# A hybrid two-layer trunk: reordered work of the DeltaNet stage on VectorE, ScalarE and TensorE

### What does this kernel compute?

```python
def gdn_mixer(h, conv_buf, S0, w_in, conv_w, a_log, dt_bias, o_norm, w_out):
    proj = h @ w_in                      # q, k, v, z for 8 heads of 128, and a, b
    ...
    conv = jax.nn.silu(conv)             # causal convolution of 4 taps over q, k, v
    q = l2_normalize(conv[..., :HK].reshape(B, T, GDN_HEADS, GDN_DK)) * (GDN_DK ** -0.5)
    k = l2_normalize(conv[..., HK:2 * HK].reshape(B, T, GDN_HEADS, GDN_DK))
    v = conv[..., 2 * HK:].reshape(B, T, GDN_HEADS, GDN_DV)
    g = -jnp.exp(a_log.astype(jnp.float32)) * jax.nn.softplus(a.astype(jnp.float32) + dt_bias.astype(jnp.float32))
    beta = jax.nn.sigmoid(b.astype(jnp.float32))
    o, S = gated_delta_rule(q, k, v, g, beta, S0)
    o = rms_norm(o, o_norm) * jax.nn.silu(z.astype(jnp.float32).reshape(B, T, GDN_HEADS, GDN_DV))
    y = o.reshape(B, T, HV).astype(h.dtype) @ w_out
    ...

# within gated_delta_rule, chunk by chunk:
    u_ = U_ - jnp.einsum('bhck,bhkv->bhcv', W_, S)
    o_ = jnp.einsum('bhck,bhkv->bhcv', qd_, S) + jnp.einsum('bhij,bhjv->bhiv', qk_, u_)
    S = gl_[..., None, None] * S + jnp.einsum('bhck,bhcv->bhkv', kd_, u_)
```

### What was edited?

In the stretch before head 0, VectorE takes the first steps of the gate rows ahead of the convolutions, the scans behind them, and the reciprocal for beta last, behind `leave(0, 3)`; the split of the next weight unit moves behind all of it (VectorE) and behind the gate functions (ScalarE). In each head, `fill` counts are shifted (the sum stays 32), `stat_head` of the head before moves behind the products kk and qk, `add_query` moves into the next head, several `convolve` steps and one `leave` move, `w_ps` is computed before `u_ps`, and in the chunk loop the product of the state with q comes right behind the product for u and starts the accumulation of o.

```diff
@@ -57,7 +57,7 @@
...
 HEAD_TILES = {
     "pe": ["gb_ps", "kk_ps", "qk_ps", "n_ps", "tk_ps", "tkb_ps", "d2_ps", "dt2_ps", "d4_ps", "dt4_ps", "y2_ps",
-           "d8_ps", "y3_ps", "tv_ps", "y4_ps"] + ["x_ps", "z_ps", "v_ps"] * 3 + ["u_ps", "w_ps", "ds_ps"] +
+           "d8_ps", "y3_ps", "tv_ps", "y4_ps"] + ["x_ps", "z_ps", "v_ps"] * 3 + ["w_ps", "u_ps", "ds_ps"] +
           ["ws_ps", "ds_ps"] * 3 + ["o_ps"],
     "act": ["gam", "gd", "et", "kd4", "nf", "kd", "d2", "d4", "dt4", "d8", "bv", "x", "x", "x", "w", "o"],
@@ -896,11 +896,10 @@
...
             nc.scalar.activation(wabh.rearrange("p k n -> p (k n)"), wabf, ACT.Copy, scale=WS).then_inc(ab_split, 1)
             nc.scalar.activation(gate[0:8, 2:3], gate[0:8, 0:1], ACT.Exp).then_inc(ab_step, 1)
-            next_split("in1", 0, 0)
             act.wait_ge(ab_step, 2)
-            nc.scalar.activation(rowt[32:40, 1, :], rowt[32:40, 0, :], ACT.Exp, scale=-1.0).then_inc(ab_step, 1)
+            nc.scalar.activation(rowt[32:40, 1, :], rowt[32:40, 0, :], ACT.Exp, scale=-1.0)
             nc.scalar.activation(rowt[0:8, 1, :], rowt[0:8, 1, :], ACT.Exp).then_inc(ab_step, 1)
-            act.wait_ge(ab_step, 4)
+            act.wait_ge(ab_step, 3)
             nc.scalar.activation(rowt[0:8, 1, :], rowt[0:8, 1, :], ACT.Ln, bias=ones[0:8, 0:1]).then_inc(ab_step, 1)
 
@@ -946,6 +945,7 @@
...
                 nc.scalar.activation(mh1[:, h, :], yn1, ACT.Copy).then_inc(m1_hi, 1)
 
+            next_split("in1", 0, 0)
             act.preload_act_table(ACT.Silu)
             silu_qk(0)
@@ -1319,6 +1319,12 @@
...
                                            ).then_inc(ab_split, 1)
             dve.wait_ge(rstd_ready, 3)
+            leave(0, 0)
+            dve.wait_ge(ab_ps, 1)
+            link(nc.vector.tensor_tensor(paired(rowt[0:40, 0, :]), P[0:40, 4:6, 0:CH], paired(rstd[0:40, :]), MUL))
+            link(nc.vector.tensor_scalar(rowt[0:8, 2, :], rowt[0:8, 0, :], gate[0:8, 1:2], 0.0, ADD, MAX))
+            link(nc.vector.tensor_scalar(rowt[0:8, 3, :], rowt[0:8, 0, :], gate[0:8, 1:2], 0.0, ADD, MIN))
+            nc.vector.tensor_tensor(rowt[0:8, 1, :], rowt[0:8, 3, :], rowt[0:8, 2, :], SUB).then_inc(ab_step, 1)
             def convolve(h, kind, i):
 
@@ -1332,30 +1338,22 @@
...
                 ins.then_inc(conv_done, 1)
 
-            leave(0, 0)
-            for i in range(4):
-                convolve(0, 0, i)
             leave(0, 1)
-            for i in range(4):
-                convolve(0, 1, i)
-            next_split("in1", 0, 0)
-            dve.wait_ge(ab_ps, 1)
-            link(nc.vector.tensor_tensor(paired(rowt[0:40, 0, :]), P[0:40, 4:6, 0:CH], paired(rstd[0:40, :]), MUL))
-            link(nc.vector.tensor_scalar(rowt[0:8, 2, :], rowt[0:8, 0, :], gate[0:8, 1:2], 0.0, ADD, MAX))
-            link(nc.vector.tensor_scalar(rowt[0:8, 3, :], rowt[0:8, 0, :], gate[0:8, 1:2], 0.0, ADD, MIN))
-            nc.vector.tensor_tensor(rowt[0:8, 1, :], rowt[0:8, 3, :], rowt[0:8, 2, :], SUB).then_inc(ab_step, 1)
-            dve.wait_ge(ab_step, 3)
-            link(nc.vector.tensor_scalar(rowt[32:40, 1, :], rowt[32:40, 1, :], 1.0, None, ADD))
-            nc.vector.reciprocal(rows[32:40, :], rowt[32:40, 1, :])
-            dve.wait_ge(ab_step, 5)
+            for kind in range(2):
+                for i in range(4):
+                    convolve(0, kind, i)
+            leave(0, 2)
+            dve.wait_ge(ab_step, 4)
             link(nc.vector.tensor_tensor(rowt[0:8, 2, :], rowt[0:8, 2, :], rowt[0:8, 1, :], ADD))
             link(nc.vector.tensor_scalar(rowt[0:8, 2, :], rowt[0:8, 2, :], gate[0:8, 2:3], -1.0, MUL, MUL))
...
                 nc.vector.tensor_tensor_scan(rows[0:8, c * 128:(c + 1) * 128], ones[0:8, :],
                                              rowt[0:8, 2, c * 128:(c + 1) * 128], 0.0, MUL, ADD)
-            nc.vector.tensor_copy(rows[0:8, SEQ:], rowt[0:8, 2, SEQ:]).then_inc(rows_ready, 1)
-            leave(0, 2)
+            nc.vector.tensor_copy(rows[0:8, SEQ:], rowt[0:8, 2, SEQ:])
             leave(0, 3)
+            link(nc.vector.tensor_scalar(rowt[32:40, 1, :], rowt[32:40, 1, :], 1.0, None, ADD))
+            nc.vector.reciprocal(rows[32:40, :], rowt[32:40, 1, :]).then_inc(rows_ready, 1)
+            next_split("in1", 0, 0)
 
             def split_quarter(u, j, c):
@@ -1436,6 +1434,8 @@
...
                 p, n = h + 1, h - 1
                 k = qkvc[:, h % 2, 1, 0:SEQ]
+                if n >= 0:
+                    add_query(n)
                 dve.wait_ge(*G("gd", h + 1))
 
@@ -1451,8 +1451,6 @@
...
                 dve.wait_ge(*G("nt", h + 1))
                 nc.vector.tensor_tensor(four(ddt), four(nt_z), mask(2), MUL).then_inc(S["dt"], 1)
-                if p == HG:
-                    leave(h, 3)
                 dve.wait_ge(*G("n_ps", h + 1))
                 nc.vector.tensor_tensor(four(dd), four(P[:, 3, :]), mask(2), MUL).then_inc(S["d"], 1)
@@ -1461,7 +1459,9 @@
...
                                                in1=ident[:, :].unsqueeze(1).to_broadcast([128, 4, 128]),
                                                op0=MUL, op1=ADD).then_inc(S["y1"], 1)
-                if p < HG:
+                if p == HG:
+                    leave(h, 3)
+                else:
                     leave(p, 0)
                 if n >= 0:
@@ -1469,11 +1469,10 @@
...
                 dve.wait_ge(*G("tkb_ps", h + 1))
                 nc.vector.tensor_copy(Kp, P[:, 4, :]).then_inc(S["kp"], 1)
-                for i in range(3):
+                for i in range(4):
                     convolve(h, 2, i)
                 dve.wait_ge(*G("y1", h + 1))
                 add(yb, 2, ya, "y2_ps", "y2", h + 1)
-                convolve(h, 2, 3)
                 for c in range(4):
                     split_quarter(FIRST_UNIT["in1"] + 2 * h + 3, 1, c)
@@ -1486,14 +1485,14 @@
...
                     leave(p, 1)
                     convolve(p, 0, 2)
+                    convolve(p, 0, 3)
                 for l in range(3):
                     src, dst = (yb, ya) if l % 2 == 0 else (ya, yb)
                     dve.wait_ge(*G("z_ps", 3 * h + l + 1))
                     nc.vector.tensor_copy(nt_z, P[:, 7, :]).then_inc(S["z"], 1)
-                    if p < HG:
-                        if l == 0:
-                            convolve(p, 0, 3)
-                        convolve(p, 1, (0, 1, 3)[l])
+                    if p < HG and l == 0:
+                        for i in range(3):
+                            convolve(p, 1, i)
                     dve.wait_ge(*G("xt", 4 * h + l + 1))
                     add(dst, 6, src, "v_ps", "xt", 3 * h + l + 1, SUB)
@@ -1501,7 +1500,7 @@
...
                         decode_rows(h)
                         if p < HG:
-                            convolve(p, 1, 2)
+                            convolve(p, 1, 3)
                     else:
                         if p < HG:
@@ -1527,9 +1526,9 @@
...
                     if p < HG:
                         split_quarter(FIRST_UNIT["in1"] + 2 * p + 2, 0, c)
-                add_query(h)
                 if p < HG - 1:
                     leave(p, 3)
+            add_query(HG - 1)
             head_scale(HG - 1)
             project_out("out1", 3)
@@ -1977,6 +1976,7 @@
...
                 if h >= 1:
                     pe.wait_ge(*G("s", 4 * h))
+                    ready(h - 1, "o")
                 if h == 0:
                     for m in range(2):
@@ -1988,21 +1988,20 @@
...
                     for m, t in enumerate((g3, b3)):
                         nc.tensor.matmul(P[:, 2 + m, :], sel3[0:72, h % 2, :], t[0:72, 0:SEQ], start=True, stop=True)
-                    ready(h - 1, "o")
                     for m, t in enumerate((g3, b3)):
                         mm = nc.tensor.matmul(P[:, 7, 8 * m:8 * m + 8], sel3[0:72, h % 2, :], t[0:72, SEQ:],
                                               start=True, stop=True)
                 mm.then_inc(S["gb_ps"], 1)
-                if h >= 1:
-                    pe.wait_ge(nln, h + 1)
-                    stat_head(h - 1)
                 fill(3)
                 pe.wait_ge(nq, h + 1)
...
                 ready(h, "gd", "bd")
                 chunks(7, k, q, "qk_ps")
-                fill(1)
+                fill(2)
+                if h >= 1:
+                    pe.wait_ge(nln, h + 1)
+                    stat_head(h - 1)
                 ready(h, "nt")
                 turn(3, nt_z, "n_ps")
@@ -2047,7 +2046,7 @@
...
                     pe.wait_ge(*G("om", 3 * h + l + 1))
                     chunks(7, offs[l], src, "z_ps")
-                    fill(2)
+                    fill(2 if l != 1 else 1)
                     if l == 2:
                         pe.wait_ge(um_s, h + 1)
@@ -2057,7 +2056,7 @@
...
                     pe.wait_ge(*G("z", 3 * h + l + 1))
                     chunks(6, dt2_x, nt_z, "v_ps")
-                    fill(2 if l == 2 else 1)
+                    fill(1)
                     if l == 0:
```

(12 more changed lines are left out.)

### What does the profiler show before the change?

The page is one execution under the profiler, slowest core; times in us unless marked ns, Lnnn a source line. Parts: engine busy times, 40 slices in busy tenths (PEclk is TensorE's granted clock), DMA queues, the critical chain, the costliest instruction groups (busy, mean ns, idle before and its releaser), DMA issues.

```text
span 1467.6 us, 28240 instructions
## 1 busy us (share of the span) xinstructions
PE 1380.2 (94%) x11788; PEld 1162.5 (79%) x11788; DVE 671.7 (46%) x976; ACT 498.7 (34%) x707; POOL 369.9 (25%) x471
## 2 busy tenths in 40 slices
PE   6998889999999999989999999998799999999996
PEld 4765478888888888878788788886688888888885
DVE  5345534333333323657676776677443333333222
ACT  5233434223232322333344344344243222223231
POOL 2002411222221101443353353344121221221010
PEclk9999999999999999989999999999999999999998
DMA  8455612242223231200121120120222222223311
GB/s 278 151 177 198 179 60 87 90 167 89 111 86 126 101 118 57 87 30 30 58 73 43 59 87 29 59 87 16 101 87 87 97 103 94 106 97 118 119 39 59
DMA packets 31325, 140.92 MB, mean 96 GB/s; under 512 B 4457, under 2 KB 6761, under 8 KB 18954
## 3 DMA queue, kind: packets, MB, share of 16 engines
q1 hardware_dynamic: 31242, 139.75, 27.2%
HBM read 128.63 MB, written 11.11 MB: 95 GB/s over the span
## 4 chain that ended last, share of the span: by engine, by line
PE 87%; DVE 8%; ACT 2%; issue 1%; DMA 0%; POOL 0%; DVEq 0%; SPq 0%; ACTq 0%; POOLq 0%
PE P L1571 59%; PE P L1919 10%; PE P L1928 9%; PE P L1934 2%; DVE arena L1313 1%; DVE wl L1059 1%; DVE arena L1331 1%; PE P L2092 1%; ACT wh L727 1%; PE P L2083 1%; PE P L1666 1%; PE P L2054 1%; PE P L1903 1%; PE P L1771 1%; DVE arena L1380 0%
## 5 line engine op out<-in xcount | busy, mean ns | idle before, releaser
L1571 PE MATMUL P<-zh,wh 128*128 128x260 f16 x1728 | 334.9, 275 | 17.0 <-DVE wl L1059 13.2
L1571 PE MATMUL P<-zl,wh 128*128 128x260 f16 x1728 | 334.6, 275 | 0.0
L1571 PE MATMUL P<-zh,wl 128*128 128x260 f16 x1728 | 334.5, 275 | 0.0
L1571 PE MATMUL P<-arena,wh 128*128 128x260 f16 x1920 | 291.9, 273 | 6.1 <-DVE arena L1189 3.2
L1059 DVE SCALAR_TENSOR_TENSOR wl<-stage,wh 128x2048 f16<-128x2048 f32 (+1 forms) x77 | 189.4, 2459 | 224.4 <-ACT wh L693 196.0
L1571 PEld LDWEIGHTS P<-arena,wh 128*128 128x128 f16 x1920 | 185.5, 97 | 36.6 <-issue 3.5
L1571 PEld LDWEIGHTS P<-zh,wh 128*128 128x128 f16 x1728 | 166.8, 97 | 49.9 <-issue 23.0
L1571 PEld LDWEIGHTS P<-zh,wl 128*128 128x128 f16 x1728 | 168.1, 97 | 27.1
L1571 PEld LDWEIGHTS P<-zl,wh 128*128 128x128 f16 x1728 | 168.0, 97 | 27.1
L1571 PE MATMUL P<-arena,wl 128*128 128x260 f16 x960 | 184.5, 273 | 0.0
L693 ACT ACTIVATE wh<-stage 128x2048 f16<-128x2048 f32 (+1 forms) x82 | 165.6, 2020 | 7.6 <-PE P L1919 4.0
(11 more groups left out here) (317 smaller groups left out, 1538.8 us busy)
## 6 DMA issues: line engine op xcount, KB each, us to landing
stage<-w_gu SPq DMA_DIRECT2D x44, 1024.0 KB, 4.8
stage<-w_in SPq DMA_DIRECT2D x24, 1024.0 KB, 5.0
stage<-w_dn SPq DMA_DIRECT2D x16, 1408.0 KB, 5.9
arena<-cache_k SPq DMA_DIRECT2D x32, 256.0 KB, 3.2
stage<-w_out SPq DMA_DIRECT2D x8, 1024.0 KB, 6.2
arena<-cache_v SPq DMA_DIRECT2D x32, 256.0 KB, 2.9
arena<-delta_state SPq DMA_DIRECT2D x8, 512.0 KB, 3.6
o_ds<-arena SPq DMA_DIRECT2D x8, 512.0 KB, 6.9
```

What stands on the lines that cost most here:

```text
L1571: mm = nc.tensor.matmul(pm[j][:, c, :], w[:, wslot, o:o + 128], x[:, k, c * CH:(c + 1) * CH], start=(k == first and w is wh and x is xh), ...
```

### How fast was the old version?

| | before |
|---|---|
| median of 3 runs (lowest to highest) | 1469.59 us (1469.18 to 1476.56) |
| profiled execution, its own time | 1469.59 us |
| span of its trace | 1467.6 us |
| TensorE busy | 1380.2 us, 94% |
| VectorE / ScalarE / GpSimd busy | 46% / 34% / 25% |
| share of the chain that ended last | TensorE 87%, VectorE 8%, ScalarE 2%, issue 1% |
| mean granted clock of TensorE | 0.988 |

### What happened to the run time?

Slower: a run takes 1.1% more time than it did.

The changed kernel took 1486.8 us, the median of four runs (1486.07 to 1489.12), against 1469.97 us for the kernel before beside them: a ratio of 1.0107, 95% interval 1.008 to 1.0134 (ratios here are estimates over all runs and not the quotients of two medians). The forecast was 1464.3 us, range 1457 to 1470. Single executions of either kernel differ by 7 to 8 us with the mean clock that TensorE was granted (the kernel before, beside the later runs: 1467 to 1472 us at 0.986 to 0.990, 1476 to 1480 us at 0.978 to 0.981; the changed one: 1479.54 us at 0.988, 1486.07 to 1489.12 us at 0.980 to 0.983), so at a like clock the change costs about 10 us. The two traces, both at 0.988, show the same difference.

The account below looks back on a forecast made before the run. TensorE was taken to bound the head loop, waiting mostly on VectorE. Net 1.0 to 1.2 us saved a head, 7 to 8.5 us over seven heads, less 3 us ahead of head 0, gave about 5 us: 1464.3 us, range 1457 to 1470.

Parts of the forecast that it names:

- The three waits for the shared accumulator go: TensorE in each head: new fill counts remove all three accumulator waits of 0.88 us, 15.9 us over six heads.
- The copy of z comes in time, 0.43 us a head saved: In each head: TensorE's 0.43 us wait for the copy of z goes; with the accumulator waits, 3.07 us a head saved.
- About 0.6 us of new waits in the solve, 0.2 us ahead of u: Triangular solve and u: fewer fills and three convolution steps in a row give back about 0.6 and 0.2 us.
- The moved statistics matmul costs about 0.9 us a head: Head's start: statistics matmul behind kk leaves one fill of three to hide the chain to kb; about 0.9 us lost.
- Between chunks about 0.2 us is lost twice: Between chunks: taking the q product out of the state update's latency gap (0.61 us wait) loses about 0.2 us twice.
- The lead-in costs 3 us: Ahead of head 0: reciprocal moved last, gate rows about 6 us later, gate matmuls start 3 us later (631.3, not 628.3).
- the forecast had 1.0 to 1.2 us: Each head: net saving of about 1.0 to 1.2 us, after new waits are taken from the 3.07 us saved.
- The forecast's case against itself, 1473 us: Whole kernel: packed waits all reappear as VectorE latency (convolutions ahead of additions), late start costs 5 us; about 1473 us.
- the heads, forecast at 7 to 8.5 us saved: Seven heads: net about 1.0 to 1.2 us a head saved, 7 to 8.5 us together.

### Why was the prediction wrong?

The main cause of the measured loss is that the shifted fills, with one more step placed ahead of the copy of z, moved two convolution steps of VectorE into the time in which GpSimd multiplies the decode states, and the two engines' instructions did not run side by side: the pair took 3.01 us where it takes 1.55 us when GpSimd's multiplication is cut from 128x1024 to 128x8 elements, with VectorE's order untouched. That cut alone took a steady head from 54.62 to 53.15 us (53.45 us before the change) and TensorE's wait for the copy of z, an intermediate product of the triangular solve, from 8.9 to 1.2 us over six heads. Putting the convolution steps alone back to their old places took the head to 52.90 us.

The Trainium skill, page "SBUF — State Buffer", section "Who interferes with whom", says that a VectorE instruction with two inputs in SBUF contends with a GpSimd instruction that reads SBUF, and that the pair of ports which they share is an exclusive lock. The traces agree for the convolution step, which has two such inputs: with the convolution steps put back, begun 0.22 us after GpSimd's multiplication of 1.89 us, one step took 2.22 us instead of 0.74 us and ended 0.55 us after it.

Point by point:

- *The three waits for the shared accumulator go.* Right: 15.9 us over six heads became 2.5 us. The remainder is a new wait of 0.42 us at the start of each head that the forecast did not have: with the statistics matmul moved away, too little stands between the last part of a tile and the first of the next, and the wait was gone in the run with it (and `add_query`) put back.
- *The copy of z comes in time, 0.43 us a head saved.* Wrong, and this is the step that failed. The forecast gave no reason for it and no price to VectorE's steps at their new time. Before, VectorE stood idle for 2.38 us while GpSimd multiplied, because the tile it waited for was late; the same late tile made TensorE wait 0.88 us for its reading. With the tile early, that idle time, which had kept the two engines apart, was gone too. The wait for the copy grew to 1.27 us at the first product v, from 2.6 to 8.9 us over six heads for all of them.
- *About 0.6 us of new waits in the solve, 0.2 us ahead of u.* Right in kind: the second transposition now waits 0.46 us for an addition behind three convolution steps (2.7 us over six heads), and this stays with the small multiplication, so it is the order's doing. The first product of the chunks waits 0.20 us for u.
- *The moved statistics matmul costs about 0.9 us a head.* Right in size: on top of the convolution steps put back, returning it to its old place, together with `add_query`, took a head from 52.90 to 51.97 us.
- *Between chunks about 0.2 us is lost twice.* As forecast in size: two waits of 0.22 us a head, 2.2 us in the ten that fall between 690 and 1000 us.
- *The lead-in costs 3 us.* Right, with 3.4 us: from the product of the gate rows to head 0's gate matmuls 21.2 us became 24.6 us; with the lead-in changed alone it was 24.7 us, while the time of that kernel (ratio 1.0006, interval 0.9976 to 1.0036) could not be told from that of before.

The copy of z does not account for the whole distance to the forecast. With GpSimd's multiplication cut down a head took 53.15 us, only 0.30 us less than before the change, where the forecast had 1.0 to 1.2 us. What took the other 0.7 to 0.9 us a head was not isolated; it lies among the waits above and in a TensorE busy time that rose from 50.19 to 50.81 us a head. The forecast's case against itself, 1473 us, was the nearest to what happened: it had the convolution steps eat the whole gain as new waits, but not grow longer (and 5 us on 1469.6 us would be 1474.6 us).

So the heads, forecast at 7 to 8.5 us saved, cost 7.0 us over six steady heads and 2.2 us in head 0. With the 3.4 us of the lead-in, 0.5 us behind the heads and 3.1 us less in a stretch that the diff does not touch, that is the 10.0 us between the two traces. The timed medians lie 16.8 us apart. The changed kernel's timed executions had a mean granted clock of 0.980 to 0.983, while three of the four of the kernel before took 1469 to 1470 us, its time at about 0.989. Kernels with either half of the change, and the kernel before itself, were seen at both clocks, so the rest is not put down to the change; whether the change makes the lower clock more frequent is not shown. Of the 2.2 us in head 0, none comes from the lead-in: changed alone, it left head 0 at 59.2 us, against 59.1 us before. Putting the convolution steps back returned 1.0 us (61.3 to 60.3 us); the other 1.2 us was not taken apart.

### What carries over to other kernels?

A wait that is taken away moves the work behind it forward: before adding up old durations, look at what the other engines do at the new time, VectorE against GpSimd first. A blocked VectorE instruction shows as a longer one, not as a wait, so compare the mean of one group (for a convolution step 844 against 1018 ns here) and single instructions with one another. The mean points to the place but does not price it: with the convolution steps put back it was still 1007 ns, while a head took 52.90 us instead of 54.62 us; one long step and not two then stood ahead of the copy that TensorE waits for. Work that is in no hurry belongs behind the copy or addition that TensorE waits for, not ahead of it.

### What did the runs show of the hardware that was not expected?

Two convolution steps of 128x512 float32, 1.55 us together when GpSimd's multiplication was cut down, took 3.01 us when the first began 0.22 us after a GpSimd multiplication of 128x1024 had begun. The GpSimd instruction was not slowed by it: it took 1.90 us in the kernel before, with VectorE idle, and 1.90 us in the changed one.

The other way round GpSimd was the one that took longer. In the kernel before, a GpSimd copy of 128x11 elements took 0.20 us at one place, and the next of the same line and size took 0.65 us where it began 0.15 us after a convolution step (822.00 us) had begun:

```profile
818.88 0.20 POOL L542 COPY arena<-arena 128x11 f32<-128x11 f32 x1
...
822.15 0.65 POOL L542 COPY arena<-arena 128x11 f32<-128x11 f32 x1 [0.72 <-DVE arena L1313]
```
